# The end of a hybrid layer with experts: seeded PSUM banks, halves, and a return placed inside the last product

**Trace summary.** How to read it: one execution, slowest core, us unless ns; L and a number is a source line. 1 busy time by engine, 2 the same in 40 slices (tenths; PEclk the granted TensorE clock), 3 DMA queues, 4 the chain that set the end, 5 groups by cost and what they waited for, 6 DMA issues and landing times.

```text
span 1027.2 us, 11416 instructions
## 1 busy us (share of the span) xinstructions
PE 958.0 (93%) x4623; PEld 413.7 (40%) x4623; DVE 313.0 (30%) x537; ACT 179.7 (17%) x375; POOL 74.9 (7%) x64
## 2 busy tenths in 40 slices
PE   8999999999999998989898998989899898999886
PEld 7999433334343333333242333323233333333232
DVE  5898422132313122221213122231312222131224
ACT  5355411202020201001020100101020100101012
POOL 5985000000000000000000000000000000000001
PEclk9999999999999999999999999999999999999998
DMA  9878999999999999999999999999999999999993
GB/s 319 323 309 336 367 400 429 437 423 434 423 435 427 436 430 429 431 427 436 426 436 425 438 431 429 431 424 438 426 435 428 433 434 423 436 422 436 422 417 129
DMA packets 30091, 420.34 MB, mean 409 GB/s; under 512 B 4154, under 2 KB 4698, under 8 KB 11877
## 3 DMA queue, kind: packets, MB, share of 16 engines
q1 hardware_dynamic: 29563, 418.70, 96.6%
q10 hardware_dynamic: 498, 1.24, 0.3%
HBM read 418.62 MB, written 1.49 MB: 409 GB/s over the span
## 4 chain that ended last, share of the span: by engine, by line
PE 52%; DMA 45%; issue 1%; ACT 1%; ACTq 0%; POOL 0%; SPq 0%; DVE 0%; POOLq 0%; DVEq 0%
DMA ring<-in_exp_w 42%; PE psum L907 20%; PE psum L933 15%; DMA out<-work 2%; PE psum L705 2%; PE psum L707 2%; PE psum L706 2%; PE psum L802 1%; PE psum L955 1%; PE psum L739 1%; PE psum L738 1%; PE psum L737 1%; PE psum L850 1%; PE psum L804 1%; PE psum L956 1%
## 5 line engine op out<-in xcount | busy, mean ns | idle before, releaser
L907 PE MATMUL psum<-ring,work 128*64 128x512 f32 x2032 | 463.9, 605 | 43.1 <-DMA ring<-in_exp_w 42.3
L907 PEld LDWEIGHTS psum<-ring,work 128*64 128x64 f32 x2032 | 139.7, 138 | 320.8 <-issue 258.7
L933 PE MATMUL psum<-ring,work 128*64 128x512 f32 x1024 | 227.0, 595 | 8.2 <-DMA ring<-in_exp_w 7.1
L933 PEld LDWEIGHTS psum<-ring,work 128*64 128x64 f32 x1024 | 73.1, 137 | 142.6 <-issue 141.2
L1579 DVE TENSOR_TENSOR x_acc<-x_acc,psum 128x512 f32<-128x512 f32 (+1 forms) x90 | 57.5, 678 | 174.6 <-PE psum L956 174.6
L1247 ACT ACTIVATE work<-work 128x512 f32<-128x512 f32 x32 | 20.2, 630 | 512.0 <-DVE work L1591 508.0
L1606 DVE SCALAR_TENSOR_TENSOR y_low<-psum,gate_of,y_high 128x512 fp32r<-128x512 f32 x32 | 23.9, 750 | 237.2 <-ACT y_high L1255 236.5
L1591 DVE TENSOR_SCALAR work<-psum 128x512 f32<-128x512 f32 x32 | 22.1, 691 | 194.1 <-PE psum L907 194.1
L1755 POOL TENSOR_TENSOR x_norm<-x_acc,gain 128x512 f32<-128x512 f32 x2 | 2.6, 1282 | 917.1 <-DVE x_acc L1651 917.1
L1194 ACT ACTIVATE work<-psum,vecs 128x128 f32<-128x128 f32 x128 | 35.3, 382 | 108.2 <-PE psum L850 101.7
L1255 ACT ACTIVATE y_high<-psum,gate_of 128x512 fp32r<-128x512 f32 x32 | 21.9, 688 | 110.0 <-PE psum L933 97.9
(11 more groups left out here) (253 smaller groups left out, 763.0 us busy)
## 6 DMA issues: line engine op xcount, KB each, us to landing
ring<-in_exp_w SPq DMA_DIRECT2D x55, 4096.0 KB, 31.0
ring<-in_exp_w SPq DMA_DIRECT2D x74, 2048.0 KB, 25.4
ring<-in_exp_w SPq DMA_DIRECT2D x12, 1024.0 KB, 26.5
ring<-in_w_in SPq DMA_DIRECT2D x3, 2048.0 KB, 20.2
ring<-in_w_out SPq DMA_DIRECT2D x1, 4096.0 KB, 12.9
held<-in_exp_w SPq DMA_DIRECT2D x1, 2048.0 KB, 11.6
ring<-in_exp_w SPq DMA_DIRECT2D x4, 512.0 KB, 23.7
ring<-in_w_in SPq DMA_DIRECT2D x3, 512.0 KB, 9.3
```

The costliest lines, as they stand in the source:

```text
L907: last = mm(psum[c * SLOTS:(c + 1) * SLOTS, bank, :], gathered_t[:, 4 * kk + j, e, :], weights[:, j, (2 * g + c) * BANK:(2 * g + c + 1) * ...
L933: last = mm(psum[e * SLOTS:(e + 1) * SLOTS, y_bank + c, :], h_t[:, 4 * i + j, e, :], ring_w2[:, slot, e, j, c * BANK:(c + 1) * BANK], star ...
```

**Starting point.**

| | before |
|---|---|
| median of 3 runs | 1029.85 us (1029.21 to 1031.96) |
| the profiled execution's own time | 1028.89 us |
| its span in the profile | 1027.2 us |
| granted TensorE clock, mean | 0.989 |
| TensorE busy (PE) | 958.0 us, 93% |
| weight loads (PEld) | 413.7 us, 40% |
| VectorE (DVE) / ScalarE (ACT) / GpSimd (POOL) | 313.0 / 179.7 / 74.9 us |
| DMA rate over the span | 409 GB/s, 420.34 MB |
| DMA rate, slices 1 to 4 of 40 (25.7 us each) | 319, 323, 309, 336 GB/s |
| DMA rate, slices 7 to 39 | 417 to 438 GB/s |
| DMA rate, slice 40 | 129 GB/s |
| chain that ended last | PE 52%, DMA 45%, issue 1%, ACT 1% |

**Task.**

```python
def moe(x, router_w, router_b, w1, b1, w2, b2):     # 288 tokens (256 prompt, 32 sample), D = F = 1024
    logits = xt @ router_w + router_b
    vals, idx = lax.top_k(logits, 4)                # 4 of 32 experts
    combine = ...                                   # softmax over the four, 0 elsewhere
    for e in range(32):
        gu = xt @ w1[e] + b1[e]
        gate = minimum(gu[:, :D_FF], 7); lin = clip(gu[:, D_FF:], -7, 7)
        out = (gate * sigmoid(1.702 * gate) * (lin + 1.0)) @ w2[e] + b2[e]
        acc = acc + combine[:, e:e + 1] * out
    return acc

x = x + mixer(rmsnorm(x))          # conv and pool heads, two projections
x = x + moe(rmsnorm(x))
y = rmsnorm(x, final_norm_g)       # prompt rows and sample rows: y_prompt, y_sample
```

**Modification.** The last periods are cut finer and put in another order. (1) SyncE loads the last w1 unit and both w2 units of pair 14 in two halves of rows with signals of their own; the last w2 unit comes as its left columns (whole), then two halves of the rows of its right columns. (2) TensorE waits for these halves one by one. The return of pair 14 stands between the halves of pair 15's first unit. In the last unit the left columns are multiplied first; after half of the right columns' rows the return of the left columns stands, then the other half, then the right columns' return. (3) Four prompt banks are seeded with `x_acc` by identity matmuls and collect both the return of pair 14 and of pair 15; the two sample banks collect both returns without a seed and are added by VectorE. (4) Squares, gains and the final scaling of prompt tiles read PSUM; VectorE makes two gained tiles, GpSimd one small one. (5) pair 15's hidden tile is copied to a buffer of its own (`h_t_last`). (6) The stores' order changes. (7) TensorE loads the count of further rounds before the last two periods, and has a copy of the end with constants for the case of no further round.

```diff
@@ -212,6 +212,7 @@
         gathered_t = work[:, 4, :].rearrange("p (k e n) -> p k e n", k=KD, e=2)
         gathered_rows = work[:, 7, :]
         h_t = work[:, 5, :].rearrange("p (k e n) -> p k e n", k=KD, e=2)
+        h_t_last = gathered_t
         y_high = nc.alloc_sbuf_tensor_at("y_high", [P, YN, BANK], F32R, offset=work_at + 4 * 6 * D)
         y_low = nc.alloc_sbuf_tensor_at("y_low", [P, YN, BANK], F32R, offset=work_at + 4 * 7 * D)
         z_conv = flat_h[:, 0:KC * T].rearrange("p (k n) -> p k n", k=KC)
@@ -242,12 +243,12 @@
 
             return (m + KC) % KD
 
-        FINAL_DVE = ((0, 0), (2, 1), (0, 1))
-        FINAL_ACT = ((1, 0), (1, 1), (2, 0))
-        LAST_BANKS = (6, 7, 2, 3, 4, 5)
-        LAST_ADDS = (0, 1, 3, 4, 5)
-        LAST_ORDER = (0, 2, 1, 3, 4, 5)
-        GAINED = ((1, 0), (1, 1))
+        LAST_BANKS = (2, 3, 4, 6, 7, 5)
+        LAST_SEEDS = (0, 1, 3, 4)
+        LAST_ORDER = (0, 1, 2, 5, 3, 4)
+        FINAL_DVE = (3, 4, 5)
+        FINAL_ACT = (0, 1, 2)
+        GAINED_DVE = (0, 1)
         FIRST_BANKS = (7, 3, 6, 4)
         CACHE_BANK = 5
         TURNED_BANKS = ((0, 1, 2), (4, 5, 6))
@@ -478,6 +480,13 @@
                 nc.sync.dma_start(ring[:, slot, e, :],
                                   rows.rearrange("e (p j) n -> p (e j n)", j=4)).then_inc(landed[slot], 16)
 
+            def load_w2_columns(pair, kk, slot, c, first, end, signal):
+                own = slice(c * BANK, (c + 1) * BANK)
+                for e in range(2):
+                    rows = exp_w2[0][bass.ds(pair * 2 + e, 1), kk * 4 * P:(kk + 1) * 4 * P, own]
+                    nc.sync.dma_start(ring_w2[:, slot, e, first:end, own],
+                                      rows.rearrange("e (p j) n -> p (e j) n", j=4)[:, first:end]).then_inc(signal, 16)
+
             def load_w2_rows(pair, kk, slot, first, end, signal):
                 for e in range(2):
                     rows = exp_w2[0][bass.ds(pair * 2 + e, 1), kk * 4 * P:(kk + 1) * 4 * P, :]
@@ -500,11 +509,16 @@
                 first = 4 if b else -2
                 for i in range(4):
                     sp.wait_ge(used, 12 * h + first + i - 3)
-                    load_w1(pair, i, (first + i) % UNITS, first=2 if kept and i == 0 else 0)
+                    slot = (first + i) % UNITS
+                    if last and i == 3:
+                        load_w1(pair, i, slot, 0, 2, w1_half_landed)
+                        load_w1(pair, i, slot, 2, 4)
+                    else:
+                        load_w1(pair, i, slot, first=2 if kept and i == 0 else 0)
                 for i in range(2):
                     sp.wait_ge(used, 12 * h + first + 4 + i - 3)
                     slot = (first + 4 + i) % UNITS
-                    if last and i == 1:
+                    if last:
                         load_w2_rows(pair - 1, i, slot, 0, 2, half_landed[slot])
                         load_w2_rows(pair - 1, i, slot, 2, 4, landed[slot])
                     else:
@@ -537,12 +551,13 @@
                 for i in range(2):
                     slot = (i - 2) % UNITS
                     sp.wait_ge(used, 12 * h - 2 + i - 3)
-                    load_w2_rows(PAIRS - 1, i, slot, 0, 2, half_landed[slot])
                     if i == 0:
+                        load_w2_rows(PAIRS - 1, i, slot, 0, 2, half_landed[slot])
                         load_w2_rows(PAIRS - 1, i, slot, 2, 4, landed[slot])
                     else:
-                        load_w2_rows(PAIRS - 1, i, slot, 2, 3, third_landed)
-                        load_w2_rows(PAIRS - 1, i, slot, 3, 4, landed[slot])
+                        load_w2_columns(PAIRS - 1, i, slot, 0, 0, 4, half_landed[slot])
+                        load_w2_columns(PAIRS - 1, i, slot, 1, 0, 2, third_landed)
+                        load_w2_columns(PAIRS - 1, i, slot, 1, 2, 4, landed[slot])
 
             def pairs(r):
                 h0 = reg(nc.sync, r * HALF, ROUNDS * HALF)
@@ -589,17 +604,18 @@
             load_last(reg(nc.sync, more * HALF + HALF, ROUNDS * HALF))
 
 
-            def store_half(t, n):
-                own = slice(n * BANK, (n + 1) * BANK)
+            def store_half(j):
+                c, t = divmod(j, NTILE)
+                own = slice(c * BANK, (c + 1) * BANK)
                 nc.sync.dma_start(y_prompt[0][t * P:(t + 1) * P, own], x_norm[:, t, own]).then_inc(stored, 16)
 
+            sp.wait_ge(final_act, 1)
+            store_half(FINAL_ACT[0])
             sp.wait_ge(final_dve, 1)
-            store_half(0, 0)
-            sp.wait_ge(final_act, 1)
-            store_half(1, 0)
-            sp.wait_ge(final_act, 2)
-            store_half(1, 1)
+            store_half(FINAL_DVE[0])
             sp.wait_ge(final_dve, 2)
+            store_half(FINAL_DVE[1])
+            sp.wait_ge(final_dve, 3)
             sp.wait_ge(final_act, 3)
             nc.sync.dma_start(y_sample.rearrange("b t d -> (b t) d"), x_norm[0:NS, 2, :]).then_inc(stored, 16)
             sp.wait_ge(stored, 16 * 6)
@@ -893,7 +909,9 @@
                         pe.wait_ge(begun_landed[slot], 16 * (b + 1 if i else 2 * b + 1))
                     if kept:
                         pe.wait_ge(held_landed, 2 * h + 2)
-                if j == (2 if direct or kept else 0):
+                    if halves:
+                        pe.wait_ge(w1_half_landed, 2 * h + 2)
+                if j == (2 if direct or kept or halves else 0):
                     pe.wait_ge(landed[slot], arrivals(h, at_unit))
                 for g in range(2):
                     bank = 2 * g + e
@@ -914,32 +932,56 @@
                 elif j == 1 and isinstance(h, int) and (direct or (h + b == 1 and i < 2)):
                     last.then_inc(half_used, 1)
 
-            def second_product(h, b, at_unit, i, h8=None, thirds=False, y_bank=4, between=None):
+            def second_product(h, b, at_unit, i):
 
                 slot = at_unit % UNITS
-                whole = 64 * h if at_unit < 0 else arrivals(h, at_unit)
-                pe.wait_ge(h_t_read, 4 * h + 2 * b )
-                if h8 is None:
-                    pe.wait_ge(landed[slot], whole)
+                pe.wait_ge(h_t_read, 4 * h + 2 * b)
+                pe.wait_ge(landed[slot], arrivals(h, at_unit))
                 for j in range(4):
-                    if h8 is not None and j == 0:
-                        pe.wait_ge(half_landed[slot], 4 * h8)
-                    if thirds and j == 2:
-                        pe.wait_ge(third_landed, 4 * h8)
-                    if h8 is not None and j == (3 if thirds else 2):
-                        pe.wait_ge(landed[slot], whole)
                     for c in range(YN):
                         for e in range(2):
-                            last = mm(psum[e * SLOTS:(e + 1) * SLOTS, y_bank + c, :], h_t[:, 4 * i + j, e, :],
+                            last = mm(psum[e * SLOTS:(e + 1) * SLOTS, 4 + c, :], h_t[:, 4 * i + j, e, :],
                                       ring_w2[:, slot, e, j, c * BANK:(c + 1) * BANK],
                                       start=False, stop=(i == 1 and j == 3), skip_group_check=True)
                         if i == 1 and j == 3 and c < YN - 1:
                             last.then_inc(y_ready, 1)
                     if j == 3:
                         last.then_inc(used, 1)
-                    if between is not None and j >= 1:
-                        between(2 * j - 2)
-                        between(2 * j - 1)
+
+            def half_product(h8, hidden, slot, i, a, y_bank):
+
+                if a == 0:
+                    pe.wait_ge(half_landed[slot], 4 * h8)
+                else:
+                    pe.wait_ge(landed[slot], 64 * h8)
+                for j in (2 * a, 2 * a + 1):
+                    for c in range(YN):
+                        for e in range(2):
+                            last = mm(psum[e * SLOTS:(e + 1) * SLOTS, y_bank + c, :], hidden[:, 4 * i + j, e, :],
+                                      ring_w2[:, slot, e, j, c * BANK:(c + 1) * BANK],
+                                      start=False, stop=(i == 1 and j == 3), skip_group_check=True)
+                        if i == 1 and j == 3 and c < YN - 1:
+                            last.then_inc(y_ready, 1)
+                if a == 1:
+                    last.then_inc(used, 1)
+
+            def last_unit(h8, between=None):
+
+                for c in range(YN):
+                    for j in range(4):
+                        if c == 0 and j == 0:
+                            pe.wait_ge(half_landed[3], 4 * h8)
+                        if c == 1 and j == 0:
+                            pe.wait_ge(third_landed, 4 * h8)
+                        if c == 1 and j == 2:
+                            if between is not None:
+                                between()
+                            pe.wait_ge(landed[3], 64 * h8)
+                        for e in range(2):
+                            last = mm(psum[e * SLOTS:(e + 1) * SLOTS, c, :], h_t_last[:, 4 + j, e, :],
```

(173 more changed lines are left out.)

3 lines of the change are left out of this document (2 added, 1 removed).

**Forecast.** The weight stream was taken to bound the kernel up to the last first product, then TensorE and a serial end; 2.8 us at the root's input plus 0.5 at the stores, about 3.3, gave 1026.2 us, range 1023.8 to 1029.0.

**After the run.** The edit hardly moved the run time (-0.34%).

The changed kernel took 1027.73 us (median of 11 runs, 1027.17 to 1029.59), the kernel before, in 11 runs beside it, 1030.08 us (1029.21 to 1035.71). The medians lie 2.35 us apart. The ratio is 0.9966 with a 95% interval of 0.9954 to 0.9978, which is 3.5 us (2.3 to 4.7) of 1030. So the change is faster, by 0.34%; whether it is by more than 0.3% lies within the interval, and the medians alone give 0.23%. The profiled execution of the changed kernel took 1028.33 us and its span is 1026.6 us; the span before was 1027.2 us, so the two traces differ by only 0.6 us.

What follows compares the result with a forecast made beforehand.

Steps and rivals of the forecast that it cites:

- TensorE catches up, and then the stream sets the start of the left columns, near 1003.5 us: Last unit: started on halves, TensorE catches up with the stream, so the left columns' product begins near 1003.5 us.
- the signal, which was put 1.5 us behind its bytes: Left columns' load in the last unit: its signal comes about 1.5 us after the bytes.
- the 2.8 us that the root's input was to gain: Final norm: the root's input comes near 1017.2 us instead of 1019.99, 2.8 us less.
- The pause of 2.9 us after the last first product, hidden behind the stream: After the last first product: TensorE's 2.9 us wait is hidden behind the stream, since it starts units on halves.
- The path from the left columns on: From the left columns' start near 1003.5 us: products, returns, y parts and two squares, to the root's input near 1017.2.
- the return of the left columns, 1.4 us: Between the halves of the right columns' product: three return tiles, six matmuls at 0.23 us, take 1.4 us.
- The stores leave earlier, by some 0.5 us: End of the kernel: stores leave a little earlier, perhaps 0.5 us.
- The way to the other side, 2 KB pieces that slow the stream by 3 us: Last unit's column loads: 2 KB pieces could cost 3 us; with extra ScalarE work, about 1031 us; slower had chance 0.06.
- The sum: Whole kernel: 2.8 us at the root's input and 0.5 at the stores, about 3.3; 5 if signals come promptly.

**Why the prediction was right, and where a step of it failed.**

**The main cause.** The changed kernel took 1027.73 us against 1030.08, a ratio of 0.9966, which is 3.5 us. It is faster because the last loads come and are waited for in halves; the rebuilt end by itself makes the kernel slower. With the halves alone put into the kernel before (and TensorE's early count of rounds with them) the ratio was 0.9979, which is 2.2 us. With only the halves taken out of the changed kernel it took 1032.75 us, 5 us more than the changed kernel and slower than the kernel before (ratio 1.0015, 1.0004 to 1.0027). The 1.3 us between the ratios 0.9966 and 0.9979 would be what the rebuilt end adds on top of the halves, but their intervals overlap. In the traces the rebuilt end left the way from the start of the last unit (the last 4 MB of w2) to the root's input (the sums of squares of the final norm) as it was: 13.69 us in the changed kernel and 13.67 in the kernel before.

**What the halves give.** In an execution without a disturbance they bring little: the last unit starts 0.3 us earlier (1006.00 for 1006.32), and the spans of the two traces differ by 0.6 us in all. The rest goes with the clock. A second trace of the kernel before had two spells of half clock (granted 0.50) at its end, each right after a pause of TensorE of 2.6 to 2.7 us; 32 matmuls took 8.78 us for 7.09, 64 took 15.20 for 13.95, and the span was 1030.1 for 1027.2 us, since nothing from the last first product (the product with w1) on waited for data and nothing could take the loss up. The halves act on this in two ways. They shorten these two pauses: in the changed kernel no pause of TensorE between 959 and 1006 us was longer than 1.23 us, and its trace had no such spell at the end. And they bring slack: with the halves alone the trace had a spell after a pause of 2.21 us ahead of them (64 matmuls in 15.65 us), TensorE waited 1.40 and 1.20 us for data after it all the same, and the span was 1026.2 us.

The executions agree. The changed kernel spreads over 2.4 us and the kernel before over 6.5 us in the same set. Over 19 executions of the kernel before the span follows the mean granted clock, from 1026.6 us at 0.989 to 1032.9 at 0.983; with the halves alone none of ten is below 0.986. At 0.988 and above the two kernels are 0.8 us apart (1026.4 and 1027.2 us, medians of 7 and 4 spans), while their medians over all executions are 2.9 us apart. No run here set the clock, and the spells at the end were seen in single traces only, so the share of each of the two ways stays open. The clock's two levels, full and half with nothing between, are what the Trainium skill states in "TensorE: Matmul & The Clock Gate", section "What's actually happening"; the windows at 0.50 and 1.00 agree with it.

**TensorE catches up, and then the stream sets the start of the left columns, near 1003.5 us: the step that failed.** It began at 1006.0. Two things in this step were wrong. The first is the signal, which was put 1.5 us behind its bytes. In the changed kernel's trace TensorE was free at 1005.4 and waited 0.6 us for the signal, until 1006.0. At that time about 0.4 MB were still to be moved, and 2.1 MB had been queued behind the left columns; if the bytes move in the order of the queue, those of the left columns were in near 1001.5 us (1.7 MB earlier, at 324 to 389 GB/s), an estimate. So the signal came some 4.5 us behind them and not 1.5, which covers the 2.5 us by which the start was missed. The second is TensorE's own work, which the prediction did not add up. From 983.77 to 1005.4 TensorE is busy almost throughout: four halves of 3.65 us, two pairs of seeds of 1.98 us each, the return of pair 14 of 3.0 us. The seeds were in no term of the sum. With the right columns' 2 MB not loaded at all the last unit still began at 1005.89, without a wait; and in this run and two more with the same work on TensorE it began 46.2 us after the last 64 matmuls of the first product, which would be 1005.2 us in the changed kernel's trace. So even a prompt signal would have brought 0.8 us and not 2.5, and the 2.8 us that the root's input was to gain became 0.3 (1019.69 for 1019.99).

**The pause of 2.9 us after the last first product, hidden behind the stream.** The prediction took the waits for whole units and this pause together. The trace has the pause as "issue": it stands just where TensorE read the count of further rounds and no transfer ended it. With the count read earlier and whole units it is gone, but a wait of 2.36 us for data stands in its place; with the halves the longest wait there is 1.23 us. So it was hidden as forecast, and it takes the halves; whether they would do it without the early count was not run.

**The path from the left columns on: right in size.** Forecast were 13.7 us from the last unit's start to the root's input (1003.5 to 1017.2), measured are 13.69. Each of its terms came within 0.4 us: the returns took 1.6 us each for the 1.4 forecast, the two squares 1.7 for 2.1. But the placement that the change is named for is what keeps this path long. The prediction counted the return of the left columns, 1.4 us, between the halves of the right columns' product, where it delays the last quarter; the quarter's data was there already, and behind it TensorE stood idle for 1.57 us. With that return put behind the product the path was 11.92 us, and the kernel took 1026.95 us (the interval of its ratio, 0.9937 to 0.9969, overlaps that of the changed kernel). Of the rebuilt end's own parts the gain behind the product (6.58 us from the product's end to the root's input before, 4.86 after) is given back by the product, which with the return inside it takes 8.8 us from start to end instead of 7.1.

**The stores leave earlier, by some 0.5 us.** From the root's input to the end of the span are 6.9 us instead of 7.2: 0.3 us.

**The way to the other side, 2 KB pieces that slow the stream by 3 us.** The pieces did move slower, 386 GB/s where 412 were moved in the same stretch before and 410 with the last unit loaded by rows, but over 4 MB that is under 1 us (4.2 MB at 386 instead of 410 GB/s: 10.9 for 10.2 us). With the last unit by rows it began at 1006.33 us and by columns at 1006.39 (both with the return behind the product), so no time was lost by it.

**The sum.** 3.3 us less and 1026.2 us were forecast; 1029.85 less 3.3 is 1026.5, so the forecast lies a little below its own sum. 2.35 us by medians and 3.5 by the ratio came, within the range, but in the traces only 0.6 us is on the path that the prediction described. The rest goes with the clock, which it did not name. That the total was near is luck in part: one term was too large by 2.5 us, and another, of about the same size, was missing.

**What to carry to other kernels.**

Where the last stretch of a kernel runs without a wait for data, every disturbance of the engine that bounds it reaches the end, and one trace may not show it: take a second trace, and look at the granted clock where the medians and the traces disagree. The mean granted clock of each execution, set against its span, shows the same without a trace. Splitting the last loads shortens the pauses and brings slack there before it brings time, and added work on the same engine (seeds of 1 us each here) eats that slack. Before a term says when the data is there, add up the engine's own work up to that point as well: here both came within 0.8 us of each other. Work may be put between two halves of a product only if the second half would otherwise wait; if a later wait on the same engine is certain anyway, as for the high and low parts here, the work belongs there.

**What the runs showed of the hardware that was not expected.**

- Pauses of 2.2 to 2.7 us of TensorE between dense matmuls were followed in some cases by a spell at half clock that cost 1.4 to 1.7 us of matmul time, and in others by none. From 388 to 856 us the kernel before has nine pauses of 2.6 us, one every 58.4 us; after five of them in the first trace and six in the second the next 32 matmuls took 8.5 to 8.8 us, and after the others 7.09. There, where the stream is the limit, a spell cost nothing: the nine starts are 58.4 us apart with a spell and without. At the end both pauses were followed by one in the second trace and neither in the first.
- The signal of a transfer comes long after its share of the bytes. In the changed kernel that of the left columns came at 1006.0 us, when of the 2.1 MB queued behind them only about 0.4 MB was missing (the GB/s of the windows from 1006 to 1011, added up). With nothing large queued behind them the DMA share fell from 1.04 to 0.78, 0.27 and 0.03 over 5 us instead of stopping at once. The Trainium skill has in "DMA: Bandwidth & Descriptors", section "Why a DMA increments its semaphore by 16 and not by 1", that the DMA engines of one transfer finish independently and that the semaphore counts them; the slow fall of the share fits that, while no run here timed the engines one by one.
